# Gate product and its addition in two steps; convolution ends, y splits, key groups and last roundings at other places in the queues

**Profiler page.** How to read it: one execution, slowest core, us unless ns; L and a number is a source line. 1 busy time by engine, 2 the same in 40 slices (tenths; PEclk the granted TensorE clock), 3 DMA queues, 4 the chain that set the end, 5 groups by cost and what they waited for, 6 DMA issues and landing times.

```text
span 1351.6 us, 23458 instructions
## 1 busy us (share of the span) xinstructions
PE 1311.9 (97%) x7901; PEld 1129.8 (84%) x7901; DVE 879.2 (65%) x1741; ACT 555.4 (41%) x1208; POOL 78.3 (6%) x99
## 2 busy tenths in 40 slices
PE   5999999999999999999999999999999999999997
PEld 2899988887888987878889998888878899778886
DVE  2686676457674489865966767654766656764355
ACT  1675655234553322222344565542445523222231
POOL 1000000020000000100010000001100000001000
PEclk9999999999999999999999999999999999999999
DMA  9422221222123333364442212122220143214322
GB/s 345 157 65 74 71 79 32 63 86 79 32 64 98 106 110 102 109 203 149 132 154 78 67 40 79 40 64 79 78 71 33 36 156 121 79 40 125 125 79 78
DMA packets 102389, 127.61 MB, mean 94 GB/s; under 512 B 4140, under 2 KB 84744, under 8 KB 102280
## 3 DMA queue, kind: packets, MB, share of 16 engines
q1 hardware_dynamic: 98088, 112.47, 25.7%
q0 software_dynamic: 4192, 13.65, 3.3%
HBM read 119.80 MB, written 6.31 MB: 93 GB/s over the span
## 4 chain that ended last, share of the span: by engine, by line
PE 82%; DVE 10%; issue 4%; DMA 2%; ACT 1%; POOL 1%; SPq 0%; DVEq 0%; ACTq 0%; POOLq 0%
PE G L1666 32%; PE G L1662 20%; PE G L1664 8%; PE BK L1688 6%; PE TO L1796 3%; PE TP L1782 3%; PE S L1773 2%; DVE w_lo L1266 2%; DMA w_raw<-in_w_branch 1%; DVE ada_sum L1293 1%; PE BK L1686 1%; PE TP L1753 1%; PE S L1775 1%; PE S L1776 1%; DMA early_raw<-in_w_ada 1%
## 5 line engine op out<-in xcount | busy, mean ns | idle before, releaser
L1266 DVE TENSOR_TENSOR w_lo<-w_raw,w_hi 128x512 fp32r<-128x512 f32 x312 | 206.2, 686 | 79.7 <-ACT w_hi L1020 79.0
L1666 PE MATMUL G<-h_hi,w_hi 128*128 128x512 f32 (+1 forms) x960 | 210.7, 356 | 0.0
L1666 PE MATMUL G<-h_hi,w_lo 128*128 128x512 f32 (+1 forms) x960 | 209.7, 355 | 0.0
L1666 PE MATMUL G<-h_lo,w_hi 128*128 128x512 f32 (+1 forms) x960 | 207.6, 354 | 0.0
L1020 ACT ACTIVATE w_hi<-w_raw 128x512 fp32r<-128x512 f32 x312 | 182.0, 623 | 43.8 <-DMA w_raw<-in_w_branch 22.7
L1666 PEld LDWEIGHTS G<-h_hi,w_lo 128*128 128x128 f32 x960 | 162.4, 188 | 18.2
L1666 PEld LDWEIGHTS G<-h_lo,w_hi 128*128 128x128 f32 x960 | 162.2, 188 | 18.4
L1666 PEld LDWEIGHTS G<-h_hi,w_hi 128*128 128x128 f32 x960 | 160.8, 188 | 17.8 <-issue 0.3
L1162 ACT ACTIVATE work<-S,neg_max 128x640 f32<-128x640 f32 (+1 forms) x120 | 85.1, 709 | 127.5 <-DVE neg_max L1461 112.8
L1662 PE MATMUL G<-w_hi,h_hi 128*128 128x512 f32 x416 | 106.0, 394 | 0.8 <-ACT w_hi L1020 0.7
L1662 PE MATMUL G<-w_lo,h_hi 128*128 128x512 f32 x416 | 104.6, 391 | 0.0
(11 more groups left out here) (268 smaller groups left out, 1838.1 us busy)
## 6 DMA issues: line engine op xcount, KB each, us to landing
w_raw<-in_w_mgate SPq DMA_DIRECT2D x32, 1024.0 KB, 5.4
w_raw<-in_w_in SPq DMA_DIRECT2D x29, 1024.0 KB, 5.5
w_raw<-in_w_ada SPq DMA_DIRECT2D x17, 1024.0 KB, 5.2
w_raw<-in_w_branch SPq DMA_DIRECT2D x32, 256.0 KB, 5.8
w_raw<-in_w_out SPq DMA_DIRECT2D x8, 1024.0 KB, 5.1
early_raw<-in_w_ada SPq DMA_DIRECT2D x6, 1024.0 KB, 10.8
work<-gate_rows POOLq DMA_DIRECT2D x4, 512.0 KB, 4.1
za<-in_x_prompt POOLq DMA_DIRECT2D x2, 512.0 KB, 8.9
```

Source lines behind the costliest of these rows:

```text
L1266: V.tensor_tensor(w_lo[:, s.n % 2, a:b, :], raw_rows(s), w_hi[:, s.n % 2, a:b, :].bitcast(F32), ALU.subtract).then_inc(lo_done, 1)
L1666: ins = mm(g[:, 0:toks.stop - toks.start], a[:, w, kt, c], b[:, kt, toks], start=first, stop=last)
```

**Old kernel.**

| what | value |
|---|---|
| median of 3 runs | 1353.61 us (1351.91 to 1354.32) |
| the profiled execution, its own time | 1353.36 us |
| its span in the trace | 1351.6 us, 23458 instructions |
| TensorE matmul (PE) | 1311.9 us busy, 97%, 7901 instructions |
| TensorE weight load (PEld) | 1129.8 us, 84% |
| VectorE (DVE) | 879.2 us, 65%, 1741 instructions |
| ScalarE (ACT) | 555.4 us, 41%, 1208 instructions |
| GpSimd (POOL) | 78.3 us, 6% |
| mean granted TensorE clock | 0.998 |

**Computes.**

```python
def short_conv_mixer(b_gate, c_gate, u, conv_w):
    g = c_gate * u
    gp = jnp.pad(g, ((0, 0), (1, 1), (0, 0)))
    y = gp[:, :-2] * conv_w[0] + gp[:, 1:-1] * conv_w[1] + gp[:, 2:] * conv_w[2]
    return b_gate * y
...
    branches = (y_a * jax.nn.silu(a_gate), y_b * jax.nn.silu(g_gate),
                y_c * jax.nn.silu(r_gate), y_d * jax.nn.silu(d_gate))
    gates = jax.nn.sigmoid(h @ p["w_mgate"])
    merged = None
    for i, y in enumerate(branches):
        term = gates[..., i * D_MODEL:(i + 1) * D_MODEL] * (y @ p["w_branch"][i])
        merged = term if merged is None else merged + term
    out = merged @ p["w_out"]
```

**Patch.** The addition of a gate's product to `merged` becomes a step of its own (`gsum`), which stands eight entries into the next gate unit, or directly behind the last unit of a branch. The four ends of the convolution (`convend`) and the two y splits of branch A, which all stood at one place, now stand at six entries. The spread of side groups takes weights, and the key groups of branch B get weight 1.3 where the query groups have 1. Retention groups start two entries earlier. At the end of a layer the split of token tile 0 stands five entries later and that of tile 1 behind the first pass of the output projection, not ahead of it. No arithmetic is added or left out.

```diff
@@ -33,6 +33,14 @@
 WARM_ADA, WARM_TURN = 1, 2
 WK = KT + 2
 TICK = 5120
+SUM_AT = 8
+CONV_END = ((5, 0, 0), (11, 0, 1), (11, 1, 0), (13, 1, 1))
+A_SPLIT = (17, 22)
+KEY_ROOM = 1.3
+B_FROM = 12
+M0_AT = 228
+M1_AT = 0
+RET_FROM = 31
 EPS = 1e-6
 KEYS = 5 * P
 CTX_KEYS = 5
@@ -73,16 +81,18 @@
     return (2 if s.kind in ("bseg", "branch") else s.seg[1] - s.seg[0]) * (width + 32)
 
 
-def spread(main, side):
-
+def spread(main, side, weigh=None):
+
+    room = [weigh(g) if weigh else 1 for g in range(len(side))]
+    ends = [sum(room[:g + 1]) for g in range(len(side))]
     out, at, done, total = [], 0, 0, sum(columns(x) for m in main for x in m)
     for m in main:
         out += m
         done += sum(columns(x) for x in m)
-        upto = done * len(side) // total
-        for s in side[at:upto]:
-            out += s
-        at = upto
+        while at < len(side) and ends[at] * total <= done * ends[-1]:
+            out += side[at]
+            at += 1
+    assert at == len(side)
     return out
 
 
@@ -212,7 +222,7 @@
 
         def gates(i, pi):
 
-            out = []
+            out, held = [], None
             for p in range(2):
                 qs = [2 * p, 2 * p + 1] if n_chunk[0] % 2 == 0 else [2 * p + 1, 2 * p]
                 ca, cb = (chunk(l, "w_mgate", i * DM + q * CW, branch=i) for q in qs)
@@ -225,8 +235,14 @@
                             steps.append(Step("pass", l=l, n=u[0].n, q=q, of=u[0]))
                             steps[-1].seg = (kt, kt + 1)
                     u[0].seg = steps.pop().seg
-                    out += [[("chunk", c, 1, 1)] * (i == 0 and k in (0, 3)) + [s] for i, s in enumerate(steps)]
-                    out += [[u[0]], [Step("bseg", of=u[1], q=0)], [Step("bseg", of=u[1], q=1)], [u[1]]]
+                    entries = [[("chunk", c, 1, 1)] * (i == 0 and k in (0, 3)) + [s] for i, s in enumerate(steps)]
+                    entries += [[u[0]], [Step("bseg", of=u[1], q=0)], [Step("bseg", of=u[1], q=1)], [u[1]]]
+                    if held:
+                        entries[SUM_AT] = entries[SUM_AT] + [Step("gsum", l=l, of=held)]
+                    held = u[1] if pi else None
+                    out += entries
+            if held:
+                out[-1] = out[-1] + [Step("gsum", l=l, of=held)]
             return out
 
 
@@ -319,7 +335,10 @@
             m[1 + 2 * i] = m[1 + 2 * i] + [Step("conv", l=l, b=i // 3, part=i % 3)]
         for b in range(2):
             m[bg + 2 + 2 * b] = m[bg + 2 + 2 * b] + [Step("conv", l=l, b=b, part=3)]
-        m[bg + 11] = m[bg + 11] + [Step("convend", l=l, b=b, half=h) for h in range(2) for b in range(2)] + ysplits("A")
+        for at, h, b in CONV_END:
+            m[bg + at] = m[bg + at] + [Step("convend", l=l, b=b, half=h)]
+        for at, part in zip(A_SPLIT, ysplits("A")):
+            m[bg + at] = m[bg + at] + [part]
         body += spread(m, query_groups(l, "D"))
 
         p4[0] = p4[0] + ysplits("D")
@@ -330,12 +349,13 @@
         m[0] = [("chunk", p4b[0][0], 1, 1)] + m[0][1:]
         for i, t, part in ((0, NT - 2, 1), (1, NT - 1, 0), (5, NT - 1, 1)):
             m[i] = m[i] + [Step("vec", l=l, br="B", t=t, part=part)]
-        body += flat(m[:12]) + spread(m[12:], key_groups(l, "B") + query_groups(l, "B"))
+        keys = key_groups(l, "B")
+        body += flat(m[:B_FROM]) + spread(m[B_FROM:], keys + query_groups(l, "B"), lambda g: KEY_ROOM if g < len(keys) else 1)
 
         u = p6 + units(p6b)
         u[0] = u[0] + ysplits("B")
-        body += flat(u[:33])
-        body += spread(u[33:] + p7, retention_groups(l))
+        body += flat(u[:RET_FROM])
+        body += spread(u[RET_FROM:] + p7, retention_groups(l))
 
         u = p8
         u[0] = ysplits("C") + [Step("gate_out", l=l)] + u[0]
@@ -343,8 +363,8 @@
             u[14 + 40 * t] = u[14 + 40 * t] + [Step("xload", l=l, t=t)]
         for c in range(2):
             u[200 + 22 * c] = u[200 + 22 * c] + [Step("gate_in", l=l, c=c)]
-        u[223] = u[223] + [Step("msplit", l=l, t=0)]
-        body += flat(u) + [Step("msplit", l=l, t=1)]
+        u[M0_AT] = u[M0_AT] + [Step("msplit", l=l, t=0)]
+        body += flat(u)
         u = p9
         outs = [u[3 * i + 2][0] for i in range(2 * NT + 2)]
         for i, s in enumerate(outs):
@@ -352,6 +372,7 @@
             u[at] = u[at] + [Step("square", l=l, t=s.t, q=s.q, of=s)]
         for t in (2, 3, 4):
             u[3 * (t - 2) + 2] = u[3 * (t - 2) + 2] + [Step("msplit", l=l, t=t)]
+        u[M1_AT] = u[M1_AT] + [Step("msplit", l=l, t=1)]
         if l + 1 < DEPTH:
 
             ahead, u[33] = u[33][0], u[33][1:]
@@ -1376,9 +1397,15 @@
                         V.scalar_tensor_tensor(out=dst, in0=t_, scalar=1.0, in1=prod, op0=ALU.add, op1=ALU.mult).then_inc(tg_used, 1)
                     else:
                         V.scalar_tensor_tensor(out=t_, in0=t_, scalar=1.0, in1=prod, op0=ALU.add, op1=ALU.mult).then_inc(bk_evac, 1)
-                        dve.wait_ge(bk_evac, s.before["bkd"] + 1)
-                        dve.wait_ge(tg_used, s.tg)
-                        V.tensor_tensor(dst, dst, t_, ALU.add).then_inc(tg_used, 1)
+                elif k == "gsum":
+                    g = s.of
+                    if g.blk < 2:
+                        t_, dst = tgs[g.tg % 2], merged[:, g.j, P:TOK]
+                    else:
+                        t_, dst = tgs[g.tg % 2].rearrange("p (b n) -> p b n", b=4), merged[:, g.j:g.j + 4, 0:P]
+                    dve.wait_ge(bk_evac, g.before["bkd"] + 1)
+                    dve.wait_ge(tg_used, g.tg)
+                    V.tensor_tensor(dst, dst, t_, ALU.add).then_inc(tg_used, 1)
                 elif k == "conv":
                     dve.wait_ge(big_evac, s.before["big_act"])
                     dve.wait_ge(tg_used, s.before["tg"])

```

**Estimate beforehand.** TensorE was taken to bound the kernel, so only its waits could be recovered: 2.7 us, about 3 and 1 make 6.7 us, less 1.2 given back; predicted 1348 us, range 1344.5 to 1352.

**Effect.** Change in run time: -0.91%.

The changed kernel takes 1340.94 us (median; 1340.25 to 1341.89) against 1353.07 us of the kernel before, measured beside it: a ratio of 0.9909, 95% interval 0.9896 to 0.9921. That is 12.1 us faster.

The account below looks back on a forecast made before the run.

Parts of the forecast that it names:

- The key turns: Key turns of the grouped-query branch wait 4.0 us in four places; key weight and moved addition should take about 3.
- the earlier retention and denser query groups: Query groups some 4% denser and retention starting two units earlier: 1.2 us of the gain given back.
- the convolution: End of second input projection: spreading convolution ends and y splits removes a 1.35 us TensorE idle per layer, 2.7 us.
- The split product brings nothing there by itself: Gates of the last stage: they already run without stalls, so separating the addition from its product gains nothing there.
- The output projection: Its beginning: weight rounding no longer behind the waiting rounding of merged tokens on ACT; 0.5 us a layer, 1 us.
- The feared other side: Denser query groups and moved addition each cost new 0.3 us waits in some twenty places: slower, 1357 us; chance of slower 0.07.

**Why the prediction was right in its direction and less than half in its size.**

**The main cause.** TensorE has no less work; it no longer waits for DVE steps that stood behind other DVE work in the queue. Half of the gain comes from one stage in each layer, the gates of branch D with the keys and queries of branch B beside them (the keys' stage): 3.36 and 3.30 us, 6.7 of the 13.0 us between the spans. PE idled 3.04 us there in layer 0 before and 0.23 us after. The next largest part, 3.34 us, comes from layer 0's stages with retention; the convolution's stages give 1.2 us and the output projection 1.3 us. By cause: giving the key groups weight 1.3, alone, took 5.1 us off the kernel; moving the additions, alone, 5.1 us; without the earlier start of retention the changed kernel gained 9.7 us in place of 12.1.

**Which steps failed.** Two terms of the sum made the forecast too small. The key turns were put at 3 us, and their stage gave 6.7. For the earlier retention and denser query groups 1.2 us were given back, where the stages with retention, with the last gates, gained 3.25 us over both layers. A third term was too large: the convolution gave 1.2 us in place of 2.7. The other 0.6 us between the spans lie ahead of the first projection, where nothing was changed.

**The key turns (the matmuls that transpose the keys), forecast at 3 of the 4.0 us that they waited: mis-sized.** The mechanism held: the turns' waits of 0.78 and 1.22 us in layer 0 vanished. The key weight alone took 2.34 and 2.63 us off the stage, where the sum had 1.5 us a layer for the weight and the addition together. I had counted the listed waits of the turns and assumed a quarter would stay. None stayed, and in layer 0 the stage held about 1 us of further idle time that went too: waits of the query steps for DVE (1.0 us for the scaled exponentials, 0.8 us for the query roundings, over the whole kernel; after, none and 0.3 us). In this stage 2.81 us of idle time went, but 3.36 us of length: about 0.5 us had stood as busy time. The Trainium skill says of this in "Perfetto Trace Analysis", section "Identifying the Most-Contended Engine", that the busy share of matmuls is a poor measure of how near a kernel is to its limit, since matmuls are pipelined. The trace agrees as far as it goes: the same 7901 matmuls stand as 1311.9 us of busy time before and 1309.8 us after, so of the 13.0 us that the span fell only 10.9 us were idle time (1351.6 - 1311.9 against 1338.6 - 1309.8).

**"The split product brings nothing there by itself", since the last gates run without stalls: right in layer 1, wrong in layer 0, and wrong as a term of the sum.** In the last gates of layer 1, 69.04 us before, nothing moved (-0.04 us). Those of layer 0 took 72.08 us, with a wait of TensorE of 1.0 us for the sum of the next layer's modulation; they became 1.09 us shorter, and 0.64 us with the additions alone moved. Besides, the step is made in the second to fourth branch, and I put no price on the other places. Moved alone, the additions took 5.1 us off; with all other moves in place and the additions left behind their products, the kernel took 1346.21 us and gained 7.7 us in place of 12.1. The mechanism is the order on DVE. In the kernel before, the addition (0.69 us) and one more step ran ahead of the cast of a key, and the next key turn then waited 1.22 us for a subtraction that stands behind that cast:

```profile
320.55 0.69 DVE L1381 TENSOR_TENSOR merged<-merged,tg 128x512 f32<-128x512 f32 x1
...
321.87 0.43 DVE L1445 CAST k_stack<-TP 64x256 fp32r<-64x256 f32 x1
```

With the additions alone moved this wait fell from 1.22 to 0.51 us. In the changed kernel the addition comes behind cast and subtraction, and the turn does not wait:

```profile
317.85 0.69 DVE L1399 SCALAR_TENSOR_TENSOR tg<-tg,BK 128x512 f32<-128x512 f32 x1 [0.27 <-PE BK L1715]
...
319.17 0.43 DVE L1472 CAST k_stack<-TP 64x256 fp32r<-64x256 f32 x1
...
320.28 0.29 DVE L1467 TENSOR_TENSOR work<-za,work 128x128 fp32r<-128x128 f32 x1 [0.24 <-ACT work L1150]
...
321.41 0.68 DVE L1408 TENSOR_TENSOR merged<-merged,tg 128x512 f32<-128x512 f32 x1
321.50 0.38 PE L1780 MATMUL TP<-cst,work 128*128 128x128 f32 x2
```

But the key weight alone removes the turns' waits too, wherever the addition stands. What the addition's place is worth on top of the weight shows in other waits: with the additions behind their products TensorE waited 0.8 us for scaled exponentials and 0.7 us for the sum of the modulation, and in the changed kernel for neither. Placed at the first entry of the next unit, the addition was ahead of the cast again, these waits were back (1.0 and 0.8 us), and the kernel took 1346.19 us: its whole part was lost.

**Retention was counted as a risk, and is a gain.** The forecast gave back 1.2 us for its earlier start and for denser query groups. In layer 0 the stages from the last projections to the last gates became 3.34 us shorter. DVE is fullest there. In the kernel before, the gates of branch B, with retention beside them, have DVE busy for 77.40 of 90.50 us in layer 0 and for 61.34 of 86.30 us in layer 1 (DVE is the third busy time, behind PE and PEld):

```profile
476.40:566.90 90.50, 87.69 (x493) 69.64 (x492) 77.40 (x152) 21.52 (x41) 6.24 (x5) 1.00 0.32 106
1133.20:1219.50 86.30, 86.30 (x484) 68.93 (x484) 61.34 (x123) 21.51 (x41) 6.17 (x5) 1.00 0.24 77
```

Layer 0 has the sums of the next layer's modulation there: 20.04 us of instructions on their tile against 4.14 us in layer 1, which is nearly the whole difference of DVE's work. PE idled 2.8 us in layer 0 and not at all in layer 1, and layer 1 won nothing (+0.09 us). That the sums are the reason fits these numbers, but no run was made without them. Start and addition work together: with the earlier start and the additions in place 1.70 us went (0.35 of them with the key weight alone), with the additions moved and the start as before 0.36 us, with both 3.34 us.

**The convolution, forecast at 2.7 us: 1.2 us.** The lump on DVE (four convolution ends and two y splits in a row) and its wait of 1.35 us are gone as foreseen; its six pieces stand at five entries now, two of the ends still together. But the second y split, moved to a later entry, now stands ahead of the next row maximum, and TensorE waits 0.56 us there; of each layer's 1.35 us about 0.6 us remain as gain. This is read from the trace alone. The changed kernel:

```profile
184.31 0.82 DVE L1432 TENSOR_TENSOR y_lo<-merged,y_hi 128x640 fp32r<-128x640 f32 x1
185.05 0.82 DVE L1488 TENSOR_REDUCE neg_max<-S 128x1 f32<-128x640 f32 x1
...
186.84 0.56 PE L1800 MATMUL S<-k_stack,q_stack 128*128 128x320 f32 x2 [0.56 <-ACT work L1183]
```

**The output projection, forecast at 1 us: 1.3 us, about right.** ACT rounds two pieces of the weights before it turns to the merged tokens, and PE begins without a wait (in layer 0 it had waited 0.34 us):

```profile
631.83 1.16 ACT L1041 ACTIVATE w_hi<-w_raw 128x512 fp32r<-128x512 f32 x2 [1.17 <-DMA w_raw<-in_w_out]
...
632.89 1.04 ACT L1218 ACTIVATE h_hi<-merged 128x1024 fp32r<-128x1024 f32 x1
...
634.03 2.06 PE L1689 MATMUL G<-w_hi,h_hi 128*128 128x512 f32 x8
```

In layer 0 the turned order alone does not do it: this stage gained 0.07 us without the moved additions and 0.60 us with them.

**The feared other side did not come.** The denser query groups were to cost new waits of 0.3 us in some twenty places. The waits of the query steps fell instead, and with the key weight alone the whole stage, queries included, became shorter. Two figures of this part were off: twenty waits of 0.3 us on top of 1348 us make 1354 us, and forty 1360, neither of them the 1357 that was named; and with 7 key groups of weight 1.3 and 25 query groups of weight 1 the query groups stand 6% closer (32 / 34.1), not 4%.

What stays open: why layer 0's output projection needs the moved additions. In the run without them the first load of its weights ended later against the matmuls, but no run was made on that.

**What to carry to other kernels.**

When one engine is nearly full and another feeds it in order, list all its waits for the feeding engine, in every stage that a reordering touches, before pricing the moves; here the idle time that went was 10.9 of the 13.0 us, and the forecast had priced three of the waits. An operation whose result is not needed soon should stand behind the steps that the full engine waits for next, and far enough: at the first entry of the next unit the move was worth nothing, eight entries further 4.4 us (12.1 against 7.7 us of gain). Where two identical layers differ in their waits, look for extra work on the feeding engine in one of them (here 16 us more on DVE in the layer that waited).

**What the runs showed of the hardware.**

Nothing unexpected of the engines. The granted clock was 0.997 to 0.999 in all profiled executions. The time until the first projection differed between executions by up to 1.3 us (35.7 to 37.0 us), and one load of weights in an otherwise equal stage cost 1.69 us in one profiled execution; so gains of about 1 us were read from the stage they belong to and not from the whole span.
